# Opening of a one-core transformer block: the modulation matrix in four column groups

## The chip, the core and the metric

One core of a Trainium2 chip runs the whole program. Its engines are TensorE (PE, with a separate weight load, PEld), VectorE (DVE), ScalarE (ACT) and GpSimd (POOL); SyncE (SP) and ACT issue the transfers. Each engine works through its own list of instructions in order, and they wait for one another by semaphores. The metric is the device time of one execution in microseconds; the time before is the median of three runs.

## The reference

One layer of a streaming encoder, for 1024 tokens of width 1024, in float32. What the change touches is the start:

```
c_act = silu(c)                                   # (1, 1024)
mod   = c_act @ ada_w + ada_b                     # ada_w: 1024 x 6144
sh1, sc1, g1, sh2, sc2, g2 = split(mod, 6)
h = rms_norm(x, norm1_w) * (1 + sc1) + sh1        # (1024, 1024)
z = h @ w_in                                      # rq, rk, ..., gr, gf
...                                               # retention, attention, merge, SwiGLU
```

The two last parts of `z`, `gr` and `gf`, are gates, 1024 columns each. Everything else in the block follows from `z` and needs `h` first, and `h` needs `sh1` and `sc1`, that is the first 2048 columns of `ada_w` (8.4 MB).

## The kernel before

**Tiling.** Tokens come as 8 tiles of 128 rows (`resid0`, loaded in four pairs), in two halves of 4 tiles. Features come as 8 blocks of 128 (`k`), taken in pairs (`kp`). A transposed *unit* `u` is one feature block for one half: four 128x128 transposes on PE into one bank of PSUM (`ps`), and then a *turn*, which multiplies by `1 + scale` and adds the shift while it copies the bank to `macc`. DVE turns the even units (`turned_part`, L2535) and ACT the odd ones (`turn_odd`, L1846). Two units make a *block pair* `i`: ACT writes its high part to `hT` (`hi_pair`, L1853) and DVE the rest, the low part (`lo_pair`, by the helper at L2501); PE multiplies high and low parts in three matmuls for each product.

**The modulation.** DVE sums `ada_w` row block by row block, scaled by the conditioning vector, into `ada_acc` (L2624): 16 pieces of 128x1024, first the eight of the scale, then the eight of the shift, through a ring of 8 pieces that SyncE fills (L773). PE multiplies `ada_acc` with ones (`vectors`), which brings the sums into columns; DVE copies these to `modT` and makes `amul = (1 + scale) * norm1_w`. POOL does nothing until all 16 sums are done.

**x.** ACT issues the load of the first half of x, squares its tiles (L1907), takes the roots and scales the rows (L1917, two of the second half on DVE, L2558). The second half is loaded by SyncE behind the matrix and the two gate tiles.

**The first products.** `first_jobs` does the first 128 columns of both gates (two tiles `j`, two halves, 24 matmuls of 128x512 for each, 96 in all, L1218): all eight blocks of half 0, then of half 1; the transposes of half 1 stand between them in PE's list.

**What follows.** The next stage (A) does the other columns of the gates in six pairs `p`, each in seven products `u` on sums and differences of blocks. ACT makes the high parts of its weights (`a_hi`, L1870), POOL the low parts (`a_low`, L1010) and their sums (`a_total`, L1014), from raw weights that SyncE loads (`a_raw_load`, L782); the load for pair 2 waits until pair 0's weights are all made. On ACT, `a_hi(0)` and `a_hi(1)` stand between block pairs 5 and 6; `a_hi(2)` and `a_hi(3)` stand behind block pair 7 and the two gates of half 0 (`first_gates`, L1893). ACT copies partial results out of PSUM in `a_snap` (L1878).

All orders are written out by hand; there is no planner.

Of the kernel before, what the change touches and what calls it, by code (L numbers as in the profile page):

```python
# [13 lines left out]
P = 128  # L14
# [34 lines left out]
A_SLOTS = (6, 7, 4, 5, 0, 1, 2, 3)  # L49
LATER = 4 * KT  # L50
# [30 lines left out]
def hybrid_block(nc, x, c, ada_w, ada_b, norm1_w, w_in, b_f, ret_proj, fox_proj, w_out, norm2_w,  # L81
# [21 lines left out]
    with ctx:  # L103
# [152 lines left out]
        ada_ring = sb("ada_ring", [P, 4, 2048], F32, st)  # L256
# [57 lines left out]
        AUSED = 2 * KT  # L314
# [68 lines left out]
        AFTER_ALOAD = 2 * 16  # L383
# [32 lines left out]
        def ada_cols(n):  # L416

            return slice(D, 2 * D) if n < KT else slice(0, D)
        def ada_piece(n):

            return ada_ring[:, n % 8 // 2, n % 2 * D:(n % 2 + 1) * D]
# [6 lines left out]
        def turned_pair(i):  # L428

            half, kp = i // 4, i % 4  # L430
            return macc[:, 4 * half:4 * half + 4, kp * 2 * P:(kp + 1) * 2 * P].rearrange("p b (k c) -> p b k c", c=P)

        def split_pair(hl, i):

            half, kp = i // 4, i % 4
            return hT[:, hl, 2 * kp:2 * kp + 2, half * HALF:(half + 1) * HALF].rearrange("p k (b c) -> p b k c", c=P)

        def norm_unit(u):

            return u // KT, u % KT  # L440
# [281 lines left out]
        def later_sem(n):  # L722

            if n < LATER_EARLY:
                return s_aload2[n % 2], 16 * (n // 2) + 16
            return s_aload[n % 4], 32 + 16 * ((n - LATER_EARLY) // 4) + 16
# [15 lines left out]
        def _(sp):  # L742
# [26 lines left out]

            for n in range(AUSED):  # L770
                if n >= 8:
                    sp.wait_ge(s_aused, n - 7)
                sp.dma_start(ada_piece(n), ada_v[n % KT * P:(n % KT + 1) * P, ada_cols(n)]).then_inc(s_aload[n % 8], 16)  # L773

            def a_raw_load(p):

                if p >= 2:
                    a_made(sp, p - 2)
                elif p == 1:
                    sp.wait_ge(s_aused, AUSED)  # L780
                for j, s0 in enumerate(a_cols(p)):
                    sp.dma_start(a_raw_of(p)[:, j], w_in_v[:, :, s0:s0 + P]).then_inc(ua_raw[p % 2], 16)  # L782
# [200 lines left out]
        def _(pool):  # L983
# [39 lines left out]
            pool.wait_ge(s_aused, AUSED)  # L1023
# [192 lines left out]
        def _(pe):  # L1216
# [34 lines left out]
            def norm_transposes(n, units):  # L1251

                for u in units:
                    half, k = norm_unit(u)
                    if k == 0:
                        pe.wait_ge(n_xn, TT * n + 4 * half + 4)
                    if u >= 4:
                        pe.wait_ge(n_tmp[u % 2], 8 * n + u // 2 - 1)
                    for b in range(4):
                        last = pe.transpose(ps[:, 4 + u % 4, blk(b)], macc[:, 4 * half + b, blk(k)], ident)  # L1260
                    last.then_inc(n_tr, 1)
            def first_jobs(places):

                for place in places:
                    pe.wait_ge(w_ready[place[0]], place[1] + 1)
                for half in range(2):
                    for k in range(KT):
                        at = KT * half + k
                        norm_transposes(0, {5: (8, 9), 6: (10, 11), 7: (12, 13), 8: (14,), 9: (15,)}.get(at, ()))
                        if k % 2 == 0:  # L1270
                            pe.wait_ge(n_lo, 4 * half + k // 2 + 1)
                        last = [job_part(2 * j + half, places[j], half, 3 * k, 3 * k + 3) for j in range(2)]
                    for j in range(2):
                        job_end(last[j], half, places[j], e_job)
            pe.wait_ge(s_const, 80)
            pe.wait_ge(s_identr, 2)
            def vectors(n, bank, blocks):

                pe.wait_ge(s_aused, (n + 1) * KT)
                for b in blocks:  # L1280
                    at = ada_cols(n * KT).start + b * P
                    last = mm(ps[:, bank, b:b + 1], ada_acc[:, at:at + P], ones[:, :], True, True)
                last.then_inc(s_mod, 1)

            vectors(0, 0, range(KT))
            norm_transposes(0, range(4))
            vectors(1, 2, range(2))
            vectors(1, 1, range(2, KT))
            norm_transposes(0, range(4, KT))

# [25 lines left out]
            pe.wait_ge(s_modT, 3)  # L1316
            first_jobs([slot_turn(T_GATE, j) for j in range(2)])
# [42 lines left out]
            def late_blocks():  # L1360

                pe.wait_ge(s_aused, AUSED + LATER)
                pe.wait_ge(s_modT, 5)
# [6 lines left out]
            def later_turned():  # L1370

                pe.wait_ge(s_modT, 6)
# [22 lines left out]
            def ret_head(h, first, forget=False):  # L1395
# [78 lines left out]
                if first:  # L1474
                    pe.wait_ge(s_modT, 4)
# [22 lines left out]
                for u in range(4):  # L1498
# [5 lines left out]
                    if first and u == 0:  # L1504
                        pe.wait_ge(s_modT, 5)
# [309 lines left out]
        def _(act):  # L1815
# [26 lines left out]
            def turn_odd(u):  # L1842

                k = norm_unit(u)[1]
                act.wait_ge(n_tr, u + 1)
                act.activation(turned(u), ps[:, 4 + u % 4, :].rearrange("p (b c) -> p b c", c=P), ACT.Identity,  # L1846
# [62 lines left out]
            def x_root(t):  # L1909

                act.wait_ge(n_ms, t + 1)
                act.activation(stat[:, 2, t:t + 1], stat[:, 1, t:t + 1], ACT.Sqrt).then_inc(n_rt, 1)

            def x_scaled(t):

                act.wait_ge(n_r, t + 1)
                act.activation(macc[:, t, :], resid0[:, t, :], ACT.Copy, scale=stat[:, 3, t:t + 1]).then_inc(n_xn, 1)  # L1917

            for t in range(6):
                if t < 4:  # L1920
                    x_square(t)
                if 0 <= t - 1 < 4:
                    x_root(t - 1)
                if t >= 2:
                    x_scaled(t - 2)
# [9 lines left out]
            x_square(4)  # L1935
            x_square(5)
            act.wait_ge(s_amul, 1)
            act.wait_ge(s_modT, 2)
# [12 lines left out]
            hi_pair(3)  # L1951
            for t in range(6, TT):
                x_scaled(t)
            for i in (4, 5):
# [10 lines left out]
            act.wait_ge(s_mod, 3)  # L1965
# [50 lines left out]
            def ret_head(h, first):  # L2016
# [79 lines left out]
                if first:  # L2096
                    act.wait_ge(s_modT, 7)
# [204 lines left out]
            act.wait_ge(s_amul, 2)  # L2302
# [193 lines left out]
        def _(dve):  # L2496
# [29 lines left out]

            def modulate():
# [4 lines left out]
                def turned_part(u):  # L2532
                    k = norm_unit(u)[1]
                    dve.wait_ge(n_tr, u + 1)
                    dve.tensor_scalar(turned(u), ps[:, 4 + u % 4, :].rearrange("p (b c) -> p b c", c=P), amul[:, k:k + 1],  # L2535
                                      modT[:, k:k + 1], ALU.mult, ALU.add).then_inc(n_tmp[0], 1)

                dve.wait_ge(s_amul, 1)
                dve.wait_ge(s_modT, 2)
                turned_part(0)  # L2540
                dve.wait_ge(s_mod, 3)
                dve.tensor_copy(modT[:, 2:KT], ps[:, 1, 2:KT]).then_inc(s_modT, 1)
                lo_pair(0)
                dve.wait_ge(s_modT, 3)
                turned_part(2)
                mean(0, 4)
                mean(0, 5)
                turned_part(4)
                lo_pair(1)
                mean(0, 6)  # L2550
                mean(0, 7)
                turned_part(6)
                lo_pair(2)
                for t in range(4, TT):
                    inverse(0, t)
                for t in range(4, 6):
                    dve.wait_ge(n_r, t + 1)
# [750 lines left out]
```

## Time and profile before

| | |
|---|---|
| median of three runs | 1915.15 us |
| the three runs | 1910.86, 1915.15, 1916.44 us |
| span of the profiled execution | 1911.6 us (no other time is given for it) |
| PE busy | 1840.5 us, 96% of the span |
| DVE, ACT, POOL busy | 1116.5, 679.9, 986.7 us |
| mean granted TensorE clock | 0.992 |

The profile is of one execution on the chip. Times are microseconds from the start of the span, unless marked ns. A row of the timeline gives start, duration, engine, line, operation, output and inputs, shape and count of a run of like instructions, and in brackets how long the engine sat idle before and what ended that. "DVE", "ACT", "PE" behind an arrow is the engine that was waited for; "issue" is time in which the engine waited for nothing that the profile shows. PE is busy nearly throughout, so its average says little: what can move is in the stretches where it waits.

### The profile page before, as it was taken

The numbers are of one execution on the slowest core, as the hardware profiler recorded it, in microseconds if no ns is written. First come the engines' busy times: TensorE is split into PE (matmuls) and PEld (weight loads), VectorE is DVE, ScalarE is ACT, GpSimd is POOL, SyncE is SP. The second block draws the span as 40 slices with busy tenths as digits, with TensorE's granted clock in tenths as the row PEclk, the third lists the DMA queues.
The fourth block names the chain that finished last, engine by engine and source line by source line (L and its number), as shares of the span: only waits on it lengthen the run. The fifth ranks groups of instructions, "written<-read, shape, count | busy, mean of one in ns | idle before, by whom it ended". The sixth has DMA issues, their size and how long they took to land. (4 is left out here: it accounts for less than half of the span.)

```text
span 1911.6 us, 24238 instructions
## 1 busy us (share of the span) xinstructions
PE 1840.5 (96%) x8636; PEld 1524.3 (80%) x8636; DVE 1116.5 (58%) x1665; ACT 679.9 (36%) x1218; POOL 986.7 (52%) x607
## 2 busy tenths in 40 slices
PE   3989999999999999999999998989999999999998
PEld 3778788888888878888888887867888888878887
DVE  5834756454554666766565548584556455656636
ACT  5643241323233323223332232454444444432123
POOL 1786634344351777775536342339788878800000
PEclk8999999999999999999999999999999999999999
DMA  9066732111020544434222126613454444399764
GB/s 332 33 176 193 227 110 47 45 29 50 24 66 14 204 150 154 165 115 154 71 77 71 44 74 252 214 34 88 154 161 136 156 152 162 115 392 367 292 226 171
DMA packets 186531, 272.18 MB, mean 142 GB/s; under 512 B 10281, under 2 KB 122825, under 8 KB 186193
## 3 DMA queue, kind: packets, MB, share of 16 engines
q1 hardware_dynamic: 176466, 243.20, 38.6%
q10 hardware_dynamic: 9984, 27.91, 4.0%
q8 instruction: 50, 0.82, 0.2%
q14 instruction: 31, 0.25, 0.0%
HBM read 194.23 MB, written 76.85 MB: 142 GB/s over the span
## 5 line engine op out<-in xcount | busy, mean ns | idle before, releaser
L1218 PE MATMUL ps<-b_hT,b_w_split 128*128 128x512 f32 x2528 | 627.9, 396 | 3.2 <-POOL b_w_split L1001 1.7
L1218 PEld LDWEIGHTS ps<-b_hT,b_w_split 128*128 128x128 f32 x2528 | 461.6, 189 | 92.5 <-issue 2.1
L998 POOL TENSOR_TENSOR b_spare<-b_w_stage 1x1 f32<-1x1 f32 x66 | 20.1, 304 | 406.2 <-PE ps L1218 315.7
L1176 POOL TENSOR_TENSOR b_wu<-b_raw,b_wu 128x512 fp32r<-128x512 f32 x110 | 166.9, 1526 | 55.4 <-ACT b_wu L2264 54.8
L999 POOL TENSOR_SCALAR b_w_split<-b_w_stage 128x1024 fp32r<-128x1024 f32 x66 | 182.8, 2770 | 0.0
L2501 DVE TENSOR_TENSOR b_macc<-ps,b_macc 128x512 f32<-128x512 f32 x188 | 122.6, 686 | 75.2 <-PE ps L1299 45.0
L1001 POOL TENSOR_TENSOR b_w_split<-b_w_stage,b_w_split 128x1024 fp32r<-128x1024 f32 x66 | 161.4, 2445 | 5.5
L2501 DVE TENSOR_TENSOR b_cb<-ps,b_snap 128x512 f32<-128x512 f32 x66 | 45.4, 687 | 166.0 <-PE ps L1741 165.3
L2171 ACT ACTIVATE b_probs<-b_probs,b_smax 128x128 f32<-128x128 f32 (+3 forms) x64 | 49.8, 778 | 193.3 <-DVE b_smax L2903 193.3
L1739 PE MATMUL ps<-b_db,b_da 128*128 128x512 f32 x280 | 109.8, 392 | 2.6 <-DMA b_da<-f_units 2.6
L1740 PE MATMUL ps<-b_db,b_da 128*128 128x512 f32 x280 | 109.5, 391 | 0.0
L1741 PE MATMUL ps<-b_db,b_da 128*128 128x512 f32 x280 | 109.4, 391 | 0.0
L1739 PE MATMUL ps<-b_act_q,b_wu 128*128 128x512 f32 x264 | 103.3, 391 | 3.0 <-DVE b_act_q L2501 3.0
L2501 DVE TENSOR_TENSOR b_pT<-ps,b_pT 128x512 fp32r<-128x512 f32 (+1 forms) x96 | 53.3, 555 | 86.1 <-ACT b_pT L2188 86.1
L1741 PE MATMUL ps<-b_act_q,b_wu 128*128 128x512 f32 x264 | 103.4, 392 | 0.0
L1740 PE MATMUL ps<-b_act_q,b_wu 128*128 128x512 f32 x264 | 103.4, 392 | 0.0
L1218 PE MATMUL ps<-b_fy,b_w_split 128*128 128x512 f32 x384 | 88.8, 390 | 0.0
L1218 PE MATMUL ps<-b_kst,b_w_split 128*128 128x512 f32 x384 | 88.3, 390 | 0.0
L2188 ACT ACTIVATE b_pT<-ps 128x512 fp32r<-128x512 f32 (+1 forms) x96 | 46.1, 489 | 116.5 <-PE ps L1635 116.5
L1218 PEld LDWEIGHTS ps<-b_kst,b_w_split 128*128 128x128 f32 x384 | 71.8, 188 | 15.2 <-issue 0.4
L1218 PEld LDWEIGHTS ps<-b_fy,b_w_split 128*128 128x128 f32 x384 | 71.5, 188 | 14.4
L2384 ACT ACTIVATE b_db<-b_dr 128x2048 fp32r<-128x2048 f32 (+1 forms) x21 | 37.0, 1770 | 107.7 <-PE ps L1741 72.5
(319 smaller groups left out, 3986.6 us busy)
## 6 DMA issues: line engine op xcount, KB each, us to landing
f_units<-b_fu SPq DMA_DIRECT2D x70, 512.0 KB, 2.6
b_w_stage<-in_w_in SPq DMA_DIRECT2D x53, 512.0 KB, 4.1
down_units_d<-b_wd SPq DMA_DIRECT2D x66, 256.0 KB, 2.0
b_da<-f_units SPq DMA_DIRECT2D x11, 1536.0 KB, 6.4
b_macc<-in_ada_w SPq DMA_DIRECT2D x32, 512.0 KB, 4.8
b_dr<-down_units_d SPq DMA_DIRECT2D x14, 1024.0 KB, 9.9
b_da<-f_units SPq DMA_DIRECT2D x7, 2048.0 KB, 7.9
b_wd<-in_w_down SPq DMA_DIRECT2D x11, 1024.0 KB, 5.1
```

Source lines behind the costliest of these rows:

```text
L998: pool.tensor_tensor(spare[0:1, :], src[0:1, 0:1], src[0:1, 0:1], ALU.add)
L999: pool.tensor_scalar(hi, src, 1.0, None, ALU.mult).then_inc(w_hi[slot], 1)
L1001: pool.tensor_tensor(lo, src, f(hi), ALU.subtract).then_inc(w_ready[slot], 1)
L1176: pool.tensor_tensor(wu[:, n % RING, 1, :], src, f(wu[:, n % RING, 0, :]), ALU.subtract).then_inc(u_rdy, 1)
L1218: return pe.matmul(o, l, r, start=start, stop=stop)
L1739: pe.matmul(o, l[0], r[0], start=begin and at == 0, stop=False, skip_group_check=go_on)
L1740: pe.matmul(o, l[0], r[1], start=False, stop=False, skip_group_check=go_on)
L1741: return pe.matmul(o, l[1], r[0], start=False, stop=at == end, skip_group_check=go_on)
L2171: act.activation(p, p, ACT.Exp, bias=smax[:, 1, t:t + 1], accum_out=smax[:, 2, t:t + 1]).then_inc(a_e, 1)
L2188: act.activation(pT2[:, n % 3, 0, c0:], ps[:, 4 + n % 2, c0:], ACT.Copy).then_inc(a_pthi, 1)
L2384: act.activation(db[g % 3][:, 0, 0:n_m], dr[g % 4][:, 0:n_m], ACT.Copy).then_inc(d_hi, 1)
L2501: return dve.tensor_tensor(o, a, b, op)
```

## The change

- The first 2048 columns of `ada_w` are loaded and summed in four *column groups* `q` (`MODS`) instead of scale first and shift second. A group holds 256 columns (`MW`) of the scale and the same 256 of the shift, enough for one block pair `kp = q` of both halves. A load is 256 KB (two runs of 1 KB for each row) instead of 512 KB with rows of 4 KB; the ring (`ADA_SLOTS`) holds six pieces of two loads each. A sum is 128x256; there are 64 instead of 16, and each waits for the last but one.
- SyncE's order becomes: group 0, the two gate tiles, group 1, the second half of x, groups 2 and 3, then the raw weights of stage A (their wait for all sums goes, and so does POOL's).
- PE makes the vectors of each group when that group is summed (`mod_vectors`), and DVE copies them in `mod_columns`.
- Block pairs are taken in the order `TURNS`: three of half 0, three of half 1, then the last of each. Each pair's products stand directly behind it (`first_part`); units use three banks (`turn_at`) instead of four, and the vectors have bank 7.
- Means, roots and inverses of x are made for a half at once; the four squares of the second half stand on ACT behind block pair 1.
- `a_hi(0)` and `a_hi(1)` still stand behind block pair 5 in the list, `a_hi(2)` behind pair 7 and the gates. The counts of later waits (`MODS + 1` and so on) follow the new numbers of increments; such lines are left out below.

```diff
+MODS, MW, ADA_SLOTS = 4, 2 * P, 6
+TURNS = ((0, 0), (0, 1), (0, 2), (1, 0), (1, 1), (1, 2), (0, 3), (1, 3))
...
-            for n in range(AUSED):
-                if n >= 8:
-                    sp.wait_ge(s_aused, n - 7)
-                sp.dma_start(ada_piece(n), ada_v[n % KT * P:(n % KT + 1) * P, ada_cols(n)]).then_inc(s_aload[n % 8], 16)
+            def ada_loads(q):
+
+                for kk in range(KT // 2):
+                    n = KT // 2 * q + kk
+                    if n >= ADA_SLOTS:
+                        sp.wait_ge(s_aused, 4 * (n - ADA_SLOTS) + 4)
+                    for e in range(2):
+                        k = 2 * kk + e
+                        src = ada_v[k * P:(k + 1) * P, 0:2 * D].rearrange("p (a c) -> p a c", a=2)
+                        sp.dma_start(ada_piece(n, e), src[:, :, q * MW:(q + 1) * MW]).then_inc(s_aload[n % 8], 16)
+
+            ada_loads(0)
...
                 if p >= 2:
                     a_made(sp, p - 2)
-                elif p == 1:
-                    sp.wait_ge(s_aused, AUSED)
...
                 load(w_in_v[:, :, s0:s0 + P], T_GATE, j)
+            ada_loads(1)
             for i in range(2, 4):
                 sp.dma_start(resid0[:, 2 * i:2 * i + 2, :], x_v[:, 2 * i:2 * i + 2, :]).then_inc(s_x[i], 16)
+            for q in range(2, MODS):
+                ada_loads(q)
             a_raw_load(0)
...
-            pool.wait_ge(s_aused, AUSED)
             for j in range(2):
                 low_tile(j)
...
+            def turns(units):
 
                 for u in units:
                     half, k = norm_unit(u)
+                    if u in (0, 2 * TURNS.index((1, 0))):
+                        pe.wait_ge(n_xn, 4 * half + 4)
+                    if u >= 3:
+                        pe.wait_ge(n_tmp[(u - 3) % 2], (u - 3) // 2 + 1)
                     for b in range(4):
+                        last = pe.transpose(ps[:, turn_at(u), blk(b)], macc[:, 4 * half + b, blk(k)], ident)
                     last.then_inc(n_tr, 1)
+            def mod_vectors(q):
+
+                pe.wait_ge(s_aused, AUSED // MODS * (q + 1))
+                for a in range(2):
+                    for e in range(2):
+                        at = 4 * q + 2 * a + e
+                        last = mm(ps[:, 7, at:at + 1], mod_cols(q, a)[:, blk(e)], ones[:, :], True, True)
+                last.then_inc(s_mod, 1)
+
+            def first_part(i):
+
+                half, kp = TURNS[i]
...
+                pe.wait_ge(n_lo, i + 1)
+                for k in range(2 * kp, 2 * kp + 2):
                     for j in range(2):
+                        last = job_part(2 * j + half, first_places[j], half, 3 * k, 3 * k + 3)
+                        if k == KT - 1:
+                            job_end(last, half, first_places[j], e_job)
...
+            mod_vectors(0)
+            turns(range(4))
+            first_part(0)
+            mod_vectors(1)
+            turns((4,))
+            first_part(1)
+            mod_vectors(2)
+            turns((5, 6))
+            first_part(2)
+            turns((7, 8))
+            mod_vectors(3)
+            turns((9,))
+            for i in range(3, len(TURNS)):
+                first_part(i)
+                turns(range(2 * i + 4, min(2 * i + 6, 2 * KT)))
...
             turn_odd(1)
             hi_pair(0)
-            act.wait_ge(s_modT, 3)
             turn_odd(3)
             hi_pair(1)
-            x_square(6)
-            x_square(7)
-            turn_odd(5)
-            hi_pair(2)
             for t in range(4, TT):
-                x_root(t)
-            turn_odd(7)
-            hi_pair(3)
-            for t in range(6, TT):
+                x_square(t)
+            x_root(1)
+            for t in (4, 6):
                 x_scaled(t)
-            for i in (4, 5):
+            for i in range(2, 6):
                 turn_odd(2 * i + 1)
                 hi_pair(i)
             a_hi(0)
...
+            def mod_sums(q, kk):
+
+                n = KT // 2 * q + kk
+                dve.wait_ge(s_aload[n % 8], 32 * (n // 8) + 32)
+                for e in range(2):
+                    for a in range(2):
+                        at = 4 * n + 2 * e + a
+                        if at > 1:
+                            dve.wait_ge(s_aused, at - 1)
+                        dve.scalar_tensor_tensor(out=mod_cols(q, a), in0=ada_piece(n, e)[:, a, :],
+                                                 scalar=cact[:, 2 * kk + e:2 * kk + e + 1], in1=mod_cols(q, a),
+                                                 op0=ALU.mult, op1=ALU.add).then_inc(s_aused, 1)
...
+                mod_sums(0, 0)
+                x_mean(0)
+                mod_sums(0, 1)
+                x_inverse(0)
+                mod_sums(0, 2)
+                mod_sums(0, 3)
+                mod_columns(0)
                 turned_part(0)
                 lo_pair(0)
+                for kk in range(4):
+                    mod_sums(1, kk)
+                mod_columns(1)
                 turned_part(2)
+                mod_sums(2, 0)
+                lo_pair(1)
+                mod_sums(2, 1)
+                x_mean(1)
+                mod_sums(2, 2)
+                mod_sums(2, 3)
+                x_inverse(1)
+                for t in (5, 7):
+                    x_scaled(t)
+                mod_columns(2)
                 turned_part(4)
+                mod_sums(3, 0)
+                lo_pair(2)
                 turned_part(6)
+                mod_sums(3, 1)
                 lo_pair(3)
+                mod_sums(3, 2)
+                turned_part(8)
+                mod_sums(3, 3)
+                lo_pair(4)
+                mod_columns(3)
+                for i in range(5, len(TURNS)):
+                    turned_part(2 * i)
+                    lo_pair(i)
```

## Rows read from the trace of the kernel before

**Rows 1.** Waits of PE, whole execution: in total, times, longest.
```profile
PE ps L1218 <- DVE b_ada_acc L2624: 25.2, 2, 21.7
...
PE ps L1297 <- POOL b_a_wu L1010: 1.8, 2, 1.4
```

**Rows 2.** Timeline of PE, 20 to 70 us.
```profile
32.82 3.57 PE L1218 MATMUL ps<-b_modT,b_ada_acc 128*128 128x1 f32 x16 [3.52 <-DVE b_ada_acc L2624]
...
38.72 1.12 PE L1260 MATMUL ps<-b_ident_f,b_macc 128*128 128x128 f32 x4 [1.37 <-ACT b_macc L1846]
...
43.47 8.36 PE L1218 MATMUL ps<-b_hT,b_w_split 128*128 128x512 f32 x30
51.66 1.04 PE L1260 MATMUL ps<-b_ident_f,b_macc 128*128 128x128 f32 x8
...
60.62 9.57 PE L1218 MATMUL ps<-b_hT,b_w_split 128*128 128x512 f32 x41
```

**Rows 3.** Timeline of POOL, 30 to 250 us.
```profile
57.59 4.62 POOL L1010 TENSOR_TENSOR b_a_wu<-b_a_raw,b_a_wu 128x512 fp32r<-128x512 f32 x2 [20.08 <-ACT b_a_wu L1870]
...
65.89 4.54 POOL L1010 TENSOR_TENSOR b_a_wu<-b_a_raw,b_a_wu 128x512 fp32r<-128x512 f32 x2 [2.42 <-ACT b_a_wu L1870]
...
106.31 1.29 POOL L1010 TENSOR_TENSOR b_a_wu<-b_a_raw,b_a_wu 128x512 fp32r<-128x512 f32 x1 [5.87 <-ACT b_a_wu L1870]
```

**Rows 4.** Timeline of PE, 86 to 135 us.
```profile
121.45 0.76 PE L1297 MATMUL ps<-b_hc,b_a_wu 128*128 128x512 f32 x1 [4.35 <-ACT b_macc L1878]
```

**Rows 5.** Timeline of ACT, 60 to 250 us.
```profile
62.85 1.28 ACT L1893 ACT_TABLE_LOAD   x1
64.14 1.09 ACT L1893 ACTIVATE b_parked<-ps 128x512 f32<-128x512 f32 x2
65.11 1.16 ACT L1870 ACTIVATE b_a_wu<-b_a_raw 128x512 fp32r<-128x512 f32 x2
...
105.54 0.63 ACT L1870 ACTIVATE b_a_wu<-b_a_raw 128x512 fp32r<-128x512 f32 x1 [7.52 <-DMA b_a_raw<-in_w_in]
```

**Rows 6.** DVE by line and shape: busy, mean ns, idle.
```profile
L2624 DVE SCALAR_TENSOR_TENSOR b_ada_acc<-b_ada_ring,b_cact,b_ada_acc 128x1024 f32<-128x1024 f32 x16 | 20.6, 1284 | 1.8 <-DMA b_ada_ring<-in_ada_w 0.8
...
L2730 DVE SCALAR_TENSOR_TENSOR b_rsw<-b_rsw,b_rc,ps 128x256 f32<-128x256 f32 x24 | 11.5, 480 | 26.2 <-PE ps L1218 25.2
...
L2535 DVE TENSOR_SCALAR b_macc<-ps,b_amul,b_modT 128x512 f32<-128x512 f32 x8 | 6.5, 808 | 3.7 <-PE ps L1260 3.6
...
L2501 DVE TENSOR_TENSOR b_quad_h<-b_macc 128x1024 f32<-128x1024 f32 x2 | 4.5, 2309 | 0.0
...
L2501 DVE TENSOR_TENSOR b_parked<-ps,b_parked 128x512 f32<-128x512 f32 x6 | 3.9, 682 | 1.4 <-PE ps L1299 1.4
...
L2558 DVE TENSOR_SCALAR b_macc<-b_resid,b_stat 128x1024 f32<-128x1024 f32 x2 | 1.4, 740 | 0.0
```

**Rows 7.** Timeline of DVE, 8 to 34 and 59 to 140 us.
```profile
10.55 2.67 DVE L2624 SCALAR_TENSOR_TENSOR b_ada_acc<-b_ada_ring,b_cact,b_ada_acc 128x1024 f32<-128x1024 f32 x2 [0.75 <-DMA b_ada_ring<-in_ada_w]
...
59.83 1.23 DVE L2501 TENSOR_TENSOR b_hT<-b_macc,b_hT 128x1024 fp32r<-128x1024 f32 x1
...
103.18 1.87 DVE L2501 TENSOR_TENSOR b_parked<-ps,b_parked 128x512 f32<-128x512 f32 x3
```

**Rows 8.** Busy time by stretch, with PE clock, DMA share, GB/s.
```profile
core 0: us, PE busy (x) PEld busy (x) DVE busy (x) ACT busy (x) POOL busy (x), PEclk, DMA share, GB/s
16.00:18.00 2.00, 0.00 (x0) 0.00 (x0) 1.90 (x4) 1.90 (x3) 0.00 (x0) 1.00 1.03 412
42.00:44.00 2.00, 2.00 (x9) 1.95 (x10) 1.72 (x2) 2.00 (x4) 0.00 (x0) 0.50 1.16 289
46.00:48.00 2.00, 2.00 (x9) 1.61 (x9) 1.19 (x2) 1.91 (x7) 0.00 (x0) 0.95 0.03 8
```

**Rows 9.** ACT by line and shape, 0 to 70 us.
```profile
L1853 ACT ACTIVATE b_hT<-b_macc 128x1024 fp32r<-128x1024 f32 x8 | 8.5, 1060 | 2.0 <-DVE b_macc L2535 1.3
L1907 ACT ACTIVATE b_macc<-b_resid 128x1024 f32<-128x1024 f32 x8 | 8.4, 1045 | 4.0 <-DMA b_resid<-in_x 4.0
...
L1846 ACT ACTIVATE b_macc<-ps,b_modT,b_amul 128x512 f32<-128x512 f32 x8 | 6.2, 769 | 3.1 <-PE ps L1260 3.1
```

More of the change, by code:

```diff
@@ L1273, in first_jobs @@
+            def first_part(i):
+                half, kp = TURNS[i]
+                for j in range(2):
+                    if i == 0:
+                        pe.wait_ge(w_ready[first_places[j][0]], first_places[j][1] + 1)
+                pe.wait_ge(n_lo, i + 1)
+                for k in range(2 * kp, 2 * kp + 2):
                     for j in range(2):
-                        job_end(last[j], half, places[j], e_job)
+                        last = job_part(2 * j + half, first_places[j], half, 3 * k, 3 * k + 3)
+                        if k == KT - 1:
+                            job_end(last, half, first_places[j], e_job)
@@ L1275, in _ @@
+            first_places = [slot_turn(T_GATE, j) for j in range(2)]
             pe.wait_ge(s_const, 80)
             pe.wait_ge(s_identr, 2)
[L1277 to L1285, printed above, removed]
@@ L1907, in x_square, with x_root @@
                 act.activation(macc[:, t, :], resid0[:, t, :], ACT.Square, accum_out=stat[:, 0, t:t + 1]).then_inc(n_sq, 1)
-            def x_root(t):
-                act.wait_ge(n_ms, t + 1)
-                act.activation(stat[:, 2, t:t + 1], stat[:, 1, t:t + 1], ACT.Sqrt).then_inc(n_rt, 1)
+            def x_root(half):
+                act.wait_ge(n_ms, 4 * half + 4)
+                act.activation(stat[:, 2, 4 * half:4 * half + 4], stat[:, 1, 4 * half:4 * half + 4], ACT.Sqrt).then_inc(n_rt, 4)
             def x_scaled(t):
-                act.wait_ge(n_r, t + 1)
+                act.wait_ge(n_r, t // 4 * 4 + 4)
                 act.activation(macc[:, t, :], resid0[:, t, :], ACT.Copy, scale=stat[:, 3, t:t + 1]).then_inc(n_xn, 1)
[L1919 to L1925, printed above, removed]
+            for t in range(4):
+                x_square(t)
+            x_root(0)
+            for t in range(4):
+                x_scaled(t)
             def high_tile(j):
@@ L1964, in _ @@
             a_hi(3)
-            act.wait_ge(s_mod, 3)
+            act.wait_ge(s_mod, MODS)
             act.wait_ge(n_xn, TT)
@@ L2551, in modulate @@
-                mean(0, 7)
+                mod_sums(3, 0)
+                lo_pair(2)
                 turned_part(6)
[L2553 to L2557, printed above, removed]
-                    dve.tensor_scalar(macc[:, t, :], resid0[:, t, :], stat[:, 3, t:t + 1], None, ALU.mult).then_inc(n_xn, 1)
-                lo_pair(3)
+                mod_sums(3, 1)
+                lo_pair(3)
@@ L2570, in hc_low @@
                         lo(hc_part(u, 1, kp), by_k(hc_source(u, kp)), hc_part(u, 0, kp)).then_inc(hc_lo, 1)
-                turned_part(8)
-                for i in range(4, 7):
-                    turned_part(2 * i + 2)
-                    lo_pair(i)
-                lo_pair(7)
                 for n in range(2):
```

126 lines of the change are left out of this document (46 added, 80 removed).

## The prediction

> **What bounds the kernel now.** I read the page first: TensorE (PE) is busy 96% of the span, so the end can only move by the 71 us (1911.6 - 1840.5) in which it is not. The table of waits then says where these are. Before its first matmuls PE waits 25.2 us for the sums of the modulation matrix on VectorE (DVE) [rows 1]. That is the opening, the one part that the change touches. In PE's timeline the first product of the gate job starts at 43.47, matmuls and transposes then alternate pair by pair, and from 60.62 matmuls run on without a gap into the next stage, which begins at about 70.2 [rows 2].
>
> Is PE's arrival there what sets the end? The reader should look at what comes behind it. GpSimd (POOL) makes the low parts of the next stage's weights. It starts when ScalarE (ACT) has made the first high part (57.59), stops for ACT once more until 65.89, then works without idling to about 100 and once more, after a load, from 106.31 [rows 3]. PE waits 1.8 us for these low parts [rows 1] and 4.35 us at 121.45 [rows 4] for a copy that stands in ACT's queue behind more high parts; these wait for POOL, and at 105.54 for a load that is issued only when the first set is made [rows 5]. So up to 121 the path is ACT's third high part (65.11) -> POOL -> load -> POOL -> PE, and PE has 6.2 us of waits in it. Behind it the list of PE's waits holds only shorter ones, which move along. **The end moves by what that ACT instruction at 65.11 moves**; PE's own arrival matters only if it becomes later by more than POOL does.
>
> What stands ahead of 65.11 on ACT is the last pair: its turn and its high part, then from 62.85 a table load of 1.28, two gates of 1.09 in all [rows 5].
>
> **What the change costs, part by part.** *Sums.* 16 sums of 128x1024 at 1.284 us become 64 of 128x256. No row shows that sum, but the same operation with 256 columns takes 0.480 us elsewhere [rows 6]. They alternate between two accumulators and wait only for the last but one, so neighbours can overlap: three 128x512 adds of 0.682 us, each waiting for others long past, took 1.87 us in a row, which is a step of 0.59, 0.09 less than the duration [rows 6, 7]. I take a step of 0.39. Bounds: 0.27 (256 columns at (1284 - 480)/768 = 1.05 ns, nothing fixed left) and 0.48 (no overlap). A group of 16 takes 6.24 us, all four 25.0 against 16 x 1.39 = 22.2 before (first two: 2.67 us from start to end [rows 7], a step of 1.39).
>
> By the Trainium skill, "VectorE: DVE Perf Modes", section "The DRAIN you can't avoid", a VectorE operation does not start until the pipeline of the one before is empty. The 1.87 us disagree for operations that need not wait; if the rule held for these sums the step would be 0.48 and the sum below 18.5 instead of 14.3.
>
> *Loads.* Rows of the matrix become 1 KB instead of 4 KB. The trace has 4 KB rows at 412 GB/s and 512-byte rows at 289 [rows 8]; 1 KB lies between. From 10.55, when the first 512 KB are there [rows 7], even at 289 the stream ahead of the last group's end (7.9 MB of matrix 27.2, 1.05 MB of gate weights 3.6, 2.1 MB of x at 412: 5.1) is through by 46.5, and the last group's sums below run from 45.7 to 60. SyncE now issues 32 smaller loads at one queue, x's second half behind group two and the raw weights last; slots come free four sums at a time, before the stream gets there. I cost loads at nothing; the cover is 2 us for group two at the slow rate (its last quarter there by 26.8, wanted at 28.7) and over 5 elsewhere.
>
> *POOL's wait* for all sums goes, so the two gate tiles are ready by about 24, when the first pair is.
>
> *The order.* Here is the price. DVE, ACT and PE each now hold sums, turns, splits and products in one fixed order. Durations used: a group's vectors on PE 8 x 0.223 = 1.8 (16 took 3.57) + 0.2 to be seen; DVE turn 0.81 (step 0.73), split 1.23 (step 1.15), ACT turn 0.77, high part 1.06, square 1.05 [rows 6, 7, 9]; four transposes 0.5 at full and 1.1 at half clock; a part of 12 matmuls 2.7 at full clock (41 in 9.57, which holds the tail of the last) [rows 2] and 5.2 at half. In order:
> - 10.6: group one to 17.1. Vectors 19.1, copies 19.6, the first transposed unit 20.0, DVE's turn 20.8, ACT's turn and high part 22.8, first split to 24.1. DVE has idled 4.8.
> - Group two to 30.3, vectors and copies to 32.8 (idle 2.2).
> - Turn, quarter of group three, second split, quarter: 37.8. Then the mean of x's second half: ACT does its four squares only behind the second pair, 32.8 + 0.8 + 1.1 + 4.2 = 38.9 (idle 1.1). Rest of group three 42.3, two scaled tiles (0.74 each [rows 6]) 43.9, vectors and copies 44.9.
> - Turn, quarter of group four, third split (ends 48.4), turn, quarter: 50.7. **First new wait.** DVE's fourth split needs transposed unit 7, and that stands in PE's queue behind part 2, which starts with the third split at 48.5. Before, the clock granted was half after a PE pause of 3.5 us, at 0.50 in 42 to 44 and at 0.95 in 46 to 48, after matmuls from 43.47 [rows 2, 8]. PE pauses 3 us here, so I take part 2 at half clock for 2.7 us, then full: 4.1 (bounds 2.7 and 5.2). Then 0.7 transposes, 0.8 turn, 1.1 high part: 55.2. DVE idles 4.5; behind it stand the rest of the sums.
> - Split, quarter, turn, last quarter: 60.3. **Second new wait.** The fifth split needs unit 9, which stands in PE's queue behind the last group's vectors, which wait for the last sum: vectors 62.3, unit 9 at 63.0, turn and high part 65.0 (idle 4.7).
> - From 63.0 PE is late: five of eight parts (60 of the 96 matmuls) are still to do. Part 3 at 2.7 to 4.1, I take 3.4: 66.5; two units 67.6; part 4 70.3; units 71.4; part 5 74.1; units 75.2. ACT's turn and high part of the last pair 77.1, table load 78.4, gates (part 6 ends at 77.9) 79.4.
>
> So ACT's third high part starts at 79.4 instead of 65.11: +14.3 us. Nothing behind it changes its length, and PE arrives at about 81 instead of 70.2, 11 later, so POOL still leads. With 0.27 a step and full clock the same chain gives +8, with 0.39 and full clock +12.5, with 0.48 +16 to +19.
>
> The 14.3 are added to 1915.15: the profiled span, 1911.6, is 3.6 below that median and inside the runs' 1910.86 to 1916.44; the page gives no other time of that execution. That spread is 0.3%, so 0.3% (5.7 us) is about what can be told from no change.
>
> **The rivals.**
> 1. *No overlap of the sums* (step 0.48, also what the skill's section says). For it: every sum carries a semaphore wait. Against: the row of three adds. +18.5: 1934. It decides from a step of 0.45 up.
> 2. *POOL gives it back.* From 65.89 to 96, 13 of POOL's operations take about 2.27 us, where the same takes 1.29 at 106.31 [rows 3]; DVE runs adds on SBUF operands then, and these take 2.31 instead of the 1.23 of a split of the same size [rows 6, 7]. If the new order parts the two, POOL gains up to 13 x 0.97 = 12.6 us and the time is 1917, no change that can be told. Against: DVE's adds start when the last pair is split, POOL's low parts when the gates are done, both behind the same last pair, so both shift together. It decides if 9 or more of the 13 run alone.
> 3. *Faster: DVE does not wait.* Its own work from 10.6 is 64 x 0.39 + 8 turns x 0.73 + 8 splits x 1.15 + 2.5 of small and scaled work = 42.5: were it fed throughout, the last split would end at 53 instead of 64.5, and the time would be 1904. For it: the first part then runs on PE at 24, not 43.5, and hides behind sums. Against: I count 25 us of idle DVE up to the last split, 9.2 of it in the two waits that PE's queue makes. It decides when that idle sums to less than 11.
>
> **How the numbers follow.** The chain as summed (+8 to +16.5): 0.55, and I predict 1915.15 + 14 = 1929. Rival 1: 0.17. Other ways to be slower (a late load, a stall not seen): 0.08. Rival 2: 0.11. Rival 3: 0.09. So slower by over 0.3% 0.80, within 0.11, faster 0.09. The range leaves out the faster case and about half of rival 2 below (0.14), and 0.06 above: 1918 to 1936. The forecast's own range, both steps and both clocks, is 1923 to 1931.
>
> **What would show each step.** DVE: sums of 128x256 at about 0.48 each, a step near 0.39, group one over at 17. PE: first gate product at about 24, but gaps before parts 1, 2 and 3, and half clock in 36 to 40 and 48 to 51. DVE's two idle stretches of 4 to 5 us ahead of its fourth and fifth splits, ended by ACT's high parts. ACT's first high part of the next stage at about 70 instead of 56.8, the third at 79, POOL's chain of the same length behind it, PE's wait near 121 now near 135. Wrong would be: the last split before 65 (rival 3), POOL's operations at 1.3 (rival 2), DVE waiting for loads, or a wait between 120 and 200 that shrinks by more than 5.

## The result and the profile after

The changed kernel takes 1928.40 us (median of 4 runs, 1924.64 to 1933.93), the kernel before, on the same chip, 1914.53 (4 runs, 1910.86 to 1916.44): ratio 1.0079, 95% interval [1.0064, 1.0093]. The profiled execution of after spans 1922.8 us and took 1924.64. It is the shortest of the four, and its span is only 11.2 us longer than that of before.

PE's timeline in the kernel after, in the parts that answer to [rows 2] and [rows 4]:

```profile
17.67 1.84 PE L1233 MATMUL ps<-b_modT,b_ada_acc 128*128 128x1 f32 x8 [17.67 <-DVE b_ada_acc L2567]
...
25.58 5.42 PE L1233 MATMUL ps<-b_hT,b_w_split 128*128 128x512 f32 x12 [1.50 <-DVE b_hT L2516]
...
36.88 4.95 PE L1233 MATMUL ps<-b_hT,b_w_split 128*128 128x512 f32 x12 [3.51 <-DVE b_hT L2516]
...
48.29 4.43 PE L1233 MATMUL ps<-b_hT,b_w_split 128*128 128x512 f32 x12 [1.96 <-DVE b_hT L2516]
52.56 1.03 PE L1275 MATMUL ps<-b_ident_f,b_macc 128*128 128x128 f32 x8
60.37 1.87 PE L1233 MATMUL ps<-b_modT,b_ada_acc 128*128 128x1 f32 x8 [6.78 <-DVE b_ada_acc L2567]
62.10 1.09 PE L1275 MATMUL ps<-b_ident_f,b_macc 128*128 128x128 f32 x4
62.85 3.99 PE L1233 MATMUL ps<-b_hT,b_w_split 128*128 128x512 f32 x12
...
75.77 6.09 PE L1233 MATMUL ps<-b_hT,b_w_split 128*128 128x512 f32 x24 [0.82 <-DVE b_hT L2516]
81.70 0.39 PE L1325 MATMUL ps<-b_hT,b_a_wu 128*128 128x512 f32 x1
...
135.96 0.47 PE L1325 MATMUL ps<-b_hc,b_a_wu 128*128 128x512 f32 x1 [4.30 <-ACT b_macc L1905]
```

The first product runs 18 us earlier than before (25.58 against 43.47), the second stage begins 11.5 us later (81.70 against 70.2). The eight parts are the rows of 12 matmuls (24 for the last two together): three are done by 52.7, then comes a pause of 6.78, and five parts are left for the time behind the last sum. The wait that was at 121.45 ends at 135.96, 14.5 later. What follows it lasted 1786.8 us in this execution and 1790.2 in the profiled one of before, so the spans differ by less than the waits.

DVE's timeline in the kernel after, against [rows 7]:

```profile
19.74 2.32 DVE L2577 SCALAR_TENSOR_TENSOR b_amul<-b_modT,b_nw 128x2 f32<-128x2 f32 x1
...
25.35 6.41 DVE L2567 SCALAR_TENSOR_TENSOR b_ada_acc<-b_ada_ring,b_cact,b_ada_acc 128x256 f32<-128x256 f32 x16
...
55.21 1.23 DVE L2516 TENSOR_TENSOR b_hT<-b_macc,b_hT 128x1024 fp32r<-128x1024 f32 x1 [4.67 <-ACT b_hT L1880]
56.35 1.67 DVE L2567 SCALAR_TENSOR_TENSOR b_ada_acc<-b_ada_ring,b_cact,b_ada_acc 128x256 f32<-128x256 f32 x4
57.93 0.81 DVE L2589 TENSOR_SCALAR b_macc<-ps,b_amul,b_modT 128x512 f32<-128x512 f32 x1
58.66 1.66 DVE L2567 SCALAR_TENSOR_TENSOR b_ada_acc<-b_ada_ring,b_cact,b_ada_acc 128x256 f32<-128x256 f32 x4
65.25 1.22 DVE L2516 TENSOR_TENSOR b_hT<-b_macc,b_hT 128x1024 fp32r<-128x1024 f32 x1 [4.93 <-ACT b_hT L1880]
```

The two new waits stand in the brackets of the fourth and fifth split, 4.67 and 4.93, both for ACT's high part. Half of the last group's sums is queued behind the first of them.

ACT's timeline in the kernel after, against [rows 5]:

```profile
76.47 1.06 ACT L1880 ACTIVATE b_hT<-b_macc 128x1024 fp32r<-128x1024 f32 x1 [0.64 <-DVE b_macc L2589]
77.55 1.28 ACT L1920 ACT_TABLE_LOAD   x1
78.84 1.09 ACT L1920 ACTIVATE b_parked<-ps 128x512 f32<-128x512 f32 x2
79.81 1.15 ACT L1897 ACTIVATE b_a_wu<-b_a_raw 128x512 fp32r<-128x512 f32 x2
...
119.86 0.63 ACT L1897 ACTIVATE b_a_wu<-b_a_raw 128x512 fp32r<-128x512 f32 x1 [7.56 <-DMA b_a_raw<-in_w_in]
```

The third high part starts at 79.81 instead of 65.11 (+14.7), the one that a load holds up at 119.86 instead of 105.54 (+14.3). From there to PE's wait the chain has kept its length.

POOL's timeline in the kernel after, against [rows 3]:

```profile
70.41 2.98 POOL L1026 TENSOR_TENSOR b_a_wu<-b_a_raw,b_a_wu 128x512 fp32r<-128x512 f32 x2 [46.06 <-ACT b_a_wu L1897]
...
80.59 4.08 POOL L1026 TENSOR_TENSOR b_a_wu<-b_a_raw,b_a_wu 128x512 fp32r<-128x512 f32 x2 [5.95 <-ACT b_a_wu L1897]
...
91.36 2.27 POOL L1026 TENSOR_TENSOR b_a_wu<-b_a_wsum,b_a_wu 128x512 fp32r<-128x512 f32 x1
...
120.63 1.29 POOL L1026 TENSOR_TENSOR b_a_wu<-b_a_raw,b_a_wu 128x512 fp32r<-128x512 f32 x1 [5.89 <-ACT b_a_wu L1897]
```

From 80.59 to 120.63 are 40.04 us; before, from 65.89 to 106.31, it was 40.42. POOL gave nothing back.

### The profile page after: what moved, and what is told of

It is laid out like the page before. It is cut to its first block and busy times, and to the rows that moved or that the text cites. A ratio compares the mean times of both kernels' runs of the same rounds, so it can differ in the third digit from the quotient of the medians.

```text
span 1922.8 us, 24304 instructions
## 1 busy us (share of the span) xinstructions
PE 1843.7 (96%) x8636; PEld 1524.7 (79%) x8636; DVE 1123.0 (58%) x1705; ACT 678.8 (35%) x1212; POOL 984.2 (51%) x607
## 5 line engine op out<-in xcount | busy, mean ns | idle before, releaser
L1191 POOL TENSOR_TENSOR b_wu<-b_raw,b_wu 128x512 fp32r<-128x512 f32 x110 | 166.5, 1523 | 55.7 <-ACT b_wu L2279 55.3
```

The lines of the kernel that those rows point to most:

```text
L1191: pool.tensor_tensor(wu[:, n % RING, 1, :], src, f(wu[:, n % RING, 0, :]), ALU.subtract).then_inc(u_rdy, 1)
```

## The experiments

Ten kernels were run, in three series, each with the kernel before beside it on the same chip (medians 1913.71, 1914.38 and 1914.49 us); ratios are to these, that of after to the 1914.53 above. "PE's wait" is where the wait of [rows 4] ends, "high part" where ACT starts the third one (before: 121.45 and 65.11); "in the four from 50.69" means that the third is one of a run of four that starts there. Both are read from one profiled execution of each kernel, the times are medians.

| kernel | us | ratio, 95% interval | PE's wait | high part |
|---|---|---|---|---|
| after | 1928.40 | 1.0079 [1.0064, 1.0093] | 135.96 | 79.81 |
| units78 | 1924.98 | 1.0056 [1.0044, 1.0068] | 132.66 | 76.50 |
| unit9 | 1929.68 | 1.0082 [1.0068, 1.0096] | 137.36 | 81.23 |
| units789 | 1923.74 | 1.0056 [1.0038, 1.0073] | 130.78 | 74.63 |
| units789_part3 | 1918.22 | 1.0025 [1.0015, 1.0035] | 125.80 | 69.61 |
| before_small_sums | 1917.18 | 1.0014 [1.0006, 1.0023] | 122.94 | 66.59 |
| before_early_high | 1912.41 | 0.9985 [0.9977, 0.9994] | 118.85 | in the four from 50.69 |
| after_early_high | 1931.72 | 1.0094 [1.0079, 1.0109] | 138.86 | in the four from 55.69 |
| best_order | 1920.05 | 1.0028 [1.0020, 1.0037] | 126.40 | in the three from 49.83 |
| quiet_order | 1913.65 | 0.9998 [0.9989, 1.0008] | 121.00 | 60.73 |
| part3_early_high | 1916.93 | 1.0016 [1.0006, 1.0026] | 123.17 | in the four from 58.67 |

In all eleven the shift of PE's wait equals the shift of the median to within 1.4 us (after +14.5 and +13.9, units789 +9.3 and +10.0, after_early_high +17.4 and +17.3, before_early_high -2.6 and -2.0). So by the medians the cost of the opening is there by 121 to 139 us, and nothing later adds to it or gives it back. Single executions differ by more: from PE's wait to the end they last 1786.8 (after) to 1794.9 us (units789_part3), before 1790.2, with no trend by opening. A shift of 1 or 2 us at one kernel's wait should therefore be read together with its median.

**The two waits, one at a time.** Four edits of PE's order in after. units78:

```
-            turns((5, 6))
+            turns((5, 6, 7, 8))
             first_part(2)
-            turns((7, 8))
             mod_vectors(3)
```

> The changed kernel, with units 7 and 8 moved in PE's list from behind part 2 to ahead of it. My theory, that PE's order makes DVE's wait for the fourth split: that split starts at 50.5 instead of 55.2, everything behind it comes about 4.8 us earlier, ACT's third high part at 75 instead of 79.8, and the time is 1923.5 instead of 1928.4. Rival one, that the smaller sums or the 1 KB loads set the length of the opening: no shift, 1928. Rival two, that half clock on PE does it: part 2 keeps its 4.4 us and the end moves by less than 1 us.

DVE's timeline in units78:

```profile
50.87 1.22 DVE L2515 TENSOR_TENSOR b_hT<-b_macc,b_hT 128x1024 fp32r<-128x1024 f32 x1
```

The fourth split came at 50.87 without a wait, PE's last vectors at 56.02, 4.35 earlier, and 3.3 us of the 14.5 came back at PE's wait. That is less than the 4.8 forecast: part 3 took 5.00 us in this execution and 3.99 in after. The fifth split kept its wait of 4.93.

unit9:

```
-            turns((7, 8))
+            turns((7, 8, 9))
             mod_vectors(3)
-            turns((9,))
```

> The changed kernel, with unit 9 moved ahead of the last group's vectors in PE's list. It takes away the second wait: the fifth split starts at 60.5 instead of 65.25. If the two waits simply add up (a reading of my prediction that counts DVE's idle time), the end moves by 4.7 us, to 1923.7. By my own chain it moves by only 0.5 us, to 1928: part 3 and all that follows on PE stand behind those vectors whatever DVE does, so DVE's second wait is not on the path, PE's is. The rival that sums or loads set the length: no shift either, and the fifth split stays at 65.

DVE and PE in the kernel unit9 (timelines):

```profile
61.35 1.22 DVE L2515 TENSOR_TENSOR b_hT<-b_macc,b_hT 128x1024 fp32r<-128x1024 f32 x1
...
61.48 1.86 PE L1233 MATMUL ps<-b_modT,b_ada_acc 128*128 128x1 f32 x8 [6.35 <-DVE b_ada_acc L2566]
63.21 5.04 PE L1233 MATMUL ps<-b_hT,b_w_split 128*128 128x512 f32 x12
```

The fifth split no longer waits, and the kernel is no faster: PE's wait is 1.4 later than in after. 2.1 us were lost to the clock: part 2 took 5.49 here and 4.43 in after, where the order up to it is the same, and part 3 5.04 instead of 3.99 (granted clock 0.50 and 0.52 in 50 to 52 and 52 to 54, in after 0.67 and 1.00; 0.50 in 65 to 67, in after 1.00). Without that, by this estimate, the edit gives 0.7; the medians show no gain. The reader should look at what ends PE's pause in both kernels: the last sum. DVE's second wait came behind that sum, where nothing that PE needed first stood in DVE's queue, so by itself its 4.9 us were worth at most about 0.7. The waits do not add up.

units789 is both edits.

> Both moves together. My chain: fourth split at 50.5, fifth at 55.7, last sum over at about 55.5, third high part at 74.1, so 5.5 us less, 1923. If DVE's waits add up: 9.5 us less, 1919. If sums, loads or clock set the length: 1928.

It gained 5.2 us at PE's wait over after, 3.3 of them already in units78, and came out where the chain put it. Whether the second move adds anything to the first is not clear: 1.9 us at PE's wait, but both ratios are 1.0056.

units789_part3 puts PE's next part in the pause as well:

```
             first_part(2)
             turns((9,))
+            first_part(3)
+            turns((10, 11))
             mod_vectors(3)
-            for i in range(3, len(TURNS)):
+            for i in range(4, len(TURNS)):
```

> As the one before, and part 3 with units 10 and 11 moved ahead of the last group's vectors as well, into the time in which PE waits for the last sums. My chain: PE has one part less to do behind those vectors, third high part at 69.5 to 70.5, about 9.5 us less than the changed kernel, 1919. If PE's work behind the last vectors is not the path: as the one before, 1923. If sums, loads or clock set the length: 1928.

PE's timeline and the busy time by stretch (with the granted clock) in units789_part3:

```profile
48.91 3.02 PE L1233 MATMUL ps<-b_hT,b_w_split 128*128 128x512 f32 x12 [0.25 <-DVE b_hT L2517]
51.77 0.60 PE L1275 MATMUL ps<-b_ident_f,b_macc 128*128 128x128 f32 x4
52.35 3.02 PE L1233 MATMUL ps<-b_hT,b_w_split 128*128 128x512 f32 x12
```

```profile
50.00:55.00 5.00, 5.00 (x25) 3.96 (x24) 5.00 (x11) 1.82 (x3) 0.00 (x0) 1.00 0.02 6
60.00:65.00 5.00, 4.92 (x30) 4.02 (x28) 3.25 (x3) 2.40 (x4) 4.24 (x3) 1.00 0.00 0
```

And the same view of the kernel after:

```profile
45.00:50.00 5.00, 2.83 (x8) 2.15 (x9) 5.00 (x10) 1.89 (x3) 0.00 (x0) 0.50 0.89 230
60.00:65.00 5.00, 4.63 (x17) 4.24 (x18) 0.32 (x1) 1.61 (x2) 0.00 (x0) 0.50 0.00 0
```

Without the pauses parts 2 and 3 take 3.02 us each, and the clock reads 1.00 in 50 to 55; in after the same parts stand behind pauses of 1.96 and 6.78, begin in stretches with a clock of 0.50, and take 4.43 and 3.99. Ten of the 14.5 us are gone, as forecast, with every sum, load and group as in after and nothing changed but PE's order.

**The small sums by themselves.** before_small_sums is the kernel before with each sum done in four pieces of 256 columns, each waiting for the last but one:

```
+                for e in range(4):
+                    at = 4 * n + e
+                    if at > 1:
+                        dve.wait_ge(s_aused, at - 1)
+                    part = slice(e * 2 * P, (e + 1) * 2 * P)
```

> The kernel before, with each of VectorE's sixteen 128x1024 sums (1284 ns) done as four sums of 128x256, after the same loads and with the wait for the last but one, as after does them; nothing else is changed. At after's measured step of 0.395 us the 64 sums take 25.3 us in place of 20.5, so the last one is done about 4 us later than before (near 35 in place of 31). Theory (the loss is the order, not the sums' cost): little of the 4 us comes out at TensorE, because ScalarE's squares and scalings of x fill that time too; the third high part at 66 in place of 65.1, and 1914 to 1917 us. Rival (the sums' smaller pieces are the loss): the third high part 4 us or more later, and 1918 to 1928 us.

The two sets of vectors start at 23.50 and 36.55 on PE instead of 21.70 and 32.82, so the sums are over 3.7 us later; PE's wait moved by 1.5 and the median by 2.8, to 1917.18, just above what the theory allowed and below the rival's range. The size of the sums is a small part of the loss: ACT's squares start only when the second half of x is there (36.33 instead of 35.81 in before), and cover most of the added time. (The squares as cover are read from the two timelines, not tried.)

**Is it the third high part that sets the end?** before_early_high and after_early_high move all four ahead of the last pairs on ACT; in before:

```
+            for n in range(4):
+                a_hi(n)
-            for i in (4, 5):
+            for i in range(4, 8):
                 turn_odd(2 * i + 1)
                 hi_pair(i)
-            a_hi(0)
-            a_hi(1)
...
             first_gates(0)
-            a_hi(2)
-            a_hi(3)
```

> The kernel before, with the first four high parts of A's weights on ScalarE ahead of the fifth block pair, and none behind the first gates. The prediction says that the end moves by as much as the third high part (65.1 in before, behind the gates). If that part alone sets the pace of the stage behind it, making it some 9 us earlier gives that back until the next thing binds: 1906 to 1910 us. If several things are late together (TensorE's end of the first two jobs, and with it the slot that the fifth high part needs, near 66 in before), it gives 0 to 1 us: 1912.5 to 1914.5.

> The kernel after, with the first four high parts of A's weights on ScalarE ahead of the fifth block pair, and none behind the first gates; the third high part then comes near 67 in place of 79.8. If that part alone carries the loss, the 14 us come back: 1914 to 1917 us. If TensorE's end of the first two jobs (81.7 in place of 70.2) carries it as well, by the slots of the fifth high part, some 3 us come back: 1925 to 1926. If only TensorE's end counts: 1928.

POOL's timeline in before_early_high:

```profile
58.69 2.27 POOL L1014 TENSOR_TENSOR b_a_wsum<-b_a_raw 128x512 f32<-128x512 f32 x1
71.69 1.30 POOL L1010 TENSOR_TENSOR b_a_wu<-b_a_wsum,b_a_wu 128x512 fp32r<-128x512 f32 x1 [10.74 <-ACT b_a_wu L1870]
```

The third high part is over 13 us earlier, PE's wait 2.6 and the median 2.0, between what the two theories gave. POOL now stands idle for 10.74 until the fifth high part, which ACT does at 70.99 (before: 70.95) behind the gates of PE's last products. So two things are late together, and the first statement of the prediction holds only until the second takes over.

after_early_high did what neither theory said: it became slower than after, by 2.9 us at PE's wait. DVE, and POOL beside it, in after_early_high:

```profile
55.81 1.23 DVE L2512 TENSOR_TENSOR b_hT<-b_macc,b_hT 128x1024 fp32r<-128x1024 f32 x1 [4.96 <-ACT b_hT L1880]
56.96 5.70 DVE L2563 SCALAR_TENSOR_TENSOR b_ada_acc<-b_ada_ring,b_cact,b_ada_acc 128x256 f32<-128x256 f32 x4
62.58 0.80 DVE L2585 TENSOR_SCALAR b_macc<-ps,b_amul,b_modT 128x512 f32<-128x512 f32 x1
63.30 2.95 DVE L2563 SCALAR_TENSOR_TENSOR b_ada_acc<-b_ada_ring,b_cact,b_ada_acc 128x256 f32<-128x256 f32 x4
```

```profile
56.45 3.12 POOL L1026 TENSOR_TENSOR b_a_wu<-b_a_raw,b_a_wu 128x512 fp32r<-128x512 f32 x2 [32.39 <-ACT b_a_wu L1897]
59.53 1.44 POOL L1030 TENSOR_TENSOR b_a_wsum<-b_a_raw 128x512 f32<-128x512 f32 x1
60.93 2.85 POOL L1026 TENSOR_TENSOR b_a_wu<-b_a_raw,b_a_wu 128x512 fp32r<-128x512 f32 x2
63.74 1.44 POOL L1030 TENSOR_TENSOR b_a_wsum<-b_a_raw 128x512 f32<-128x512 f32 x1
```

Four sums that take 1.67 in after take 5.70 here, and POOL is busy over them without a gap; the turn at 62.58, which reads PSUM, keeps its 0.80. Early high parts wake POOL while DVE still sums; the last sum comes at 66 instead of 60, and PE stands idle for it:

```profile
66.31 1.86 PE L1233 MATMUL ps<-b_modT,b_ada_acc 128*128 128x1 f32 x8 [12.11 <-DVE b_ada_acc L2563]
```

**The order alone.** best_order is after with the same work in another order on PE, ACT and DVE: units 6 to 10 turned ahead of the third pair's part, parts 2 and 3 back to back, the last vectors behind unit 12, the last group's sums between DVE's turns, and the high parts of the next stage early. Its order on PE, in short:

```
+            turns((6, 7, 8, 9, 10))
             first_part(2)
+            first_part(3)
+            turns((11, 12))
             mod_vectors(3)
+            first_part(4)
+            turns((13, 14, 15))
```

> The kernel after with the same instructions, loads and group sizes in another written order on three engines: units 6 to 10 turned ahead of the third block pair, the parts of the third and fourth pair back to back, the last vectors behind unit 12, ScalarE's first two turns ahead of the squares of x's second half, the high parts of A's weights ahead of the last pairs, and VectorE's sums of group four between its turns. Theory (the loss is the waits that the order makes, none of it the split itself): no wait of VectorE over 2 us between 20 and 60, TensorE's first two jobs done near 66, third high part before 62, and 1908 to 1914 us. Rival (four groups cost VectorE more than the order can hide): 1917 or more.

It missed its forecast: 8.2 of the 13.9 us came back, so the waits alone were not the whole loss. The reason is in its rows. DVE's timeline in best_order, and POOL's at its second start:

```profile
20.16 5.33 DVE L2588 SCALAR_TENSOR_TENSOR b_ada_acc<-b_ada_ring,b_cact,b_ada_acc 128x256 f32<-128x256 f32 x4 [2.73 <-DMA b_ada_ring<-in_ada_w]
...
38.72 3.25 DVE L2588 SCALAR_TENSOR_TENSOR b_ada_acc<-b_ada_ring,b_cact,b_ada_acc 128x256 f32<-128x256 f32 x8
...
51.79 8.65 DVE L2588 SCALAR_TENSOR_TENSOR b_ada_acc<-b_ada_ring,b_cact,b_ada_acc 128x256 f32<-128x256 f32 x8
```

```profile
50.60 3.14 POOL L1026 TENSOR_TENSOR b_a_wu<-b_a_raw,b_a_wu 128x512 fp32r<-128x512 f32 x2 [26.18 <-ACT b_a_wu L1910]
```

Eight sums take 3.25 us at 38.72 and 8.65 at 51.79. POOL starts on the low parts behind the early high parts at 50.60 and works until 59.4. The four sums at 20.16 run beside its gate tiles (19.58 to 24.4).

quiet_order changes one thing in best_order: the high parts, moved back behind the turns of pairs 5 and 6.

```
-            a_hi(0)
-            a_hi(1)
-            a_hi(2)
             hi_pair(4)
             turn_odd(11)
-            a_hi(3)
+            a_hi(0)
+            a_hi(1)
             hi_pair(5)
             turn_odd(13)
+            a_hi(2)
+            a_hi(3)
```

> best_order with one edit: on ScalarE the first two high parts of A's weights come behind the turn of pair 5 and the next two behind that of pair 6, so that GpSimd's work on them no longer runs beside VectorE's last eight sums (8.65 us for 8 in best_order, at 51.8 to 60.4, with GpSimd busy from 50.6; 3.26 us for 8 elsewhere in the same trace). Theory (VectorE's sums slow down while GpSimd runs, and that is what held best_order back): the eight sums take 3.3 us, the last vectors start near 56 in place of 60.5, the stage of A near 71 in place of 76.1, and TensorE's wait for ScalarE's copy ends near 121 to 122 in place of 126.4: 1913 to 1917 us. Rival (the sums were slow for another reason, or the order costs something else): 8 us for the eight sums again, and 1919 to 1921 us.

DVE, POOL and PE in quiet_order (timelines):

```profile
51.53 3.25 DVE L2588 SCALAR_TENSOR_TENSOR b_ada_acc<-b_ada_ring,b_cact,b_ada_acc 128x256 f32<-128x256 f32 x8
...
56.98 2.54 POOL L1026 TENSOR_TENSOR b_a_wu<-b_a_raw,b_a_wu 128x512 fp32r<-128x512 f32 x2 [32.66 <-ACT b_a_wu L1910]
...
55.71 0.95 PE L1233 MATMUL ps<-b_modT,b_ada_acc 128*128 128x1 f32 x8
...
70.07 0.39 PE L1338 MATMUL ps<-b_hT,b_a_wu 128*128 128x512 f32 x1
```

POOL starts behind the sums, the same eight take 3.25 again, the vectors start 4.8 us earlier, the next stage 6.1, and the time is that of the kernel before. No load, no sum and no group differs from after. But not all of the 14 us is the waits: quiet_order also makes the third high part early (60.73), and early high parts alone brought the kernel before 2.6 us at PE's wait. Against before_early_high, where the high parts are early as well, quiet_order ends PE's wait 2.2 us later and is 1.2 us slower by the medians, at the edge of the noise.

part3_early_high is units789_part3 with the third and fourth high part directly behind the first two, where the sums are over.

> units789_part3 with the third and fourth high parts of A's weights on ScalarE right behind the first two, near 60.5 in place of 69.6; VectorE's sums are over at 56 there, so that GpSimd can't slow them. Theory (the third and the fifth high part are both on GpSimd's path; the fifth stands behind TensorE's end of the first jobs at 71.5): GpSimd is through with the first four by 68, waits for the fifth near 73, and about 2 us come back, as in before: 1915.5 to 1917. If the third high part alone sets the end, more comes back: 1914 or less. If an early start of GpSimd always costs what it gives: 1918 or more.

POOL's timeline in part3_early_high:

```profile
74.27 2.06 POOL L1026 TENSOR_TENSOR b_a_wu<-b_a_wsum,b_a_wu 128x512 fp32r<-128x512 f32 x1 [4.88 <-ACT b_a_wu L1898]
```

POOL waited 4.88 for the fifth high part, as the theory has it, and PE's wait came 2.6 earlier. How much came back is not clear: the profiled execution here is the second shortest of 12 and that of units789_part3 the longest of 9, and the intervals of the two ratios overlap. That an early start of POOL pays where no sums run is shown by before_early_high; this kernel does not contradict it.

## Why the prediction was right

**The chain** came as written, mark by mark (predicted, measured): part 2 starts 48.5, 48.29; fourth split 55.2, 55.21; last sum over 60.3, 60.3; part 3 starts 63.0, 62.85; fifth split 65.0, 65.25; last units over 75.2, 74.96; third high part 79.4, 79.81. The place and the owner of both new waits were right.

**Sums.** 0.39 a step was taken; 16 sums in 6.41 us make (6.41 - 0.47)/15 = 0.396, with 0.47 the mean of one. They overlap by 0.07, so rival 1 is out. The section of the Trainium skill that the prediction names ("VectorE: DVE Perf Modes", "The DRAIN you can't avoid") adds in the same paragraph that "A next op that is not held starts earlier". The prediction left this out, so rival 1 is not simply what the section says; the rows show such an earlier start.

**POOL's wait at nothing** was off. The step said that its removal makes the gate tiles ready by 24 and costs nothing. They were ready, but beside them DVE's scale (amul, 128x2, two inputs in SBUF) took 2.32 us instead of 0.16, and group two ended at 31.76 instead of 30.3. The delay did not reach part 2, because the vectors of groups two and three on PE took 1.05 each instead of the 1.8 counted.

**The parts' clock.** Parts 2 and 3 took 4.43 and 3.99 where 4.1 and 3.4 were taken; 0.9 us more together, both inside their bounds. Other terms gave it back: part 2 started 0.2 early, and the two units behind parts 3 and 4 held PE for 0.79 where 1.1 was counted, so the last units were over 0.2 early. The third high part still came 0.4 later than summed, because ACT's last high part waited 0.64 for DVE's turn (76.47 in ACT's timeline), a wait that the chain does not have. The steps are right; that the misses in their sizes nearly cancel is luck.

**"The end moves by what the third high part moves"** gave the right number, since in after and in the first four kernels, with only PE's order changed, that part and PE's wait moved alike (to 0.2 us); what PE does last, and with it the fifth high part, moved along there. As a rule it is too simple. In before_early_high, 13 us less for the third part gave 2.6, and then the fifth led, which stands behind PE's end of the first two jobs; in after_early_high an earlier third part lost time.

**Rival 2** fell: POOL's rows still read 2.27 and its chain is 40.04 us long against 40.42. **Rival 3** fell for this order: from 10.73 to the end of the fifth split at 66.47 DVE was busy 40.4 of 55.7 us, so it idled 15.4 (17.3 were counted there). Its mechanism is real: quiet_order leaves DVE idle for 6.9 of the 55.8 us up to the end of its last split, and is back at the time of before. But it ends at 1913.65 and not at 1904: the condition was met and the price was wrong. DVE was busy for 48.9 us there, not the 42.5 counted; 3.7 us of the difference are four sums beside POOL's gate tiles, and its last split still starts at 64.67.

So ten of the 14.5 us are shown to be PE's written order alone, with its 6.8 us pause ahead of the last vectors and five parts behind it. The rest went when the orders of ACT and DVE and the place of the high parts changed together, and about 2 us of that help the kernel before as well. What the split by itself is worth stays open: the best order found gives the time of before, and the one kernel that beat before, by 0.15% [0.06, 0.23], is before with earlier high parts.

## What to carry to other kernels

When a big reduction is cut into groups so that consumers can start early, list for each engine what stands in its queue behind every wait; the gain goes to whoever has work to put there, and here the work existed and stood behind the wait. Judge a wait by what is queued behind it and needed elsewhere: by itself one wait of 4.9 us was worth at most about 0.7 and another of 4.7 was worth 3.3. And before waking an engine earlier, look which engine works beside it then.

## What the runs showed of the hardware

VectorE's operations with two inputs in SBUF slow down several times while GpSimd runs such operations: four sums 5.70 and 5.33 us instead of 1.67, eight 8.65 instead of 3.25, a 128x2 scale 2.32 instead of 0.16; turns from PSUM kept 0.80. GpSimd lost little there (1.39 to 1.72 for an operation that takes 1.29 at 106.31 [rows 3]), but beside VectorE's 128x1024 adds it takes 2.27. The Trainium skill, "SBUF — State Buffer", section "Who interferes with whom", says that a VectorE instruction with two SBUF inputs contends with a GpSimd instruction that reads SBUF, and that one waits for the other. These rows agree: of the eight sums in best_order the median took 1.48 us (0.47 where GpSimd was through), about the 1.39 to 1.71 of the GpSimd operations beside them.
